# A hybrid attention and mixture-of-experts block on eight cores: q copied out of PSUM, another order around q, token rows fetched eight blocks ahead

## What was changed

What it does, part by part.

- **q leaves PSUM by a copy.** ACT copies each q tile to SBUF (`qraw`, two buffers, float32) right behind its square; `q_norm` reads the copy, and the PSUM bank is free when the copy is done (`act_qc`). `xr` gets a second buffer, and q_norm waits only for the rotation of two tiles ago.
- **Another order around q.** On PE the first q transposes come behind gates 2, the second behind gates 3; the first x transposes come ahead of branches 4. On ACT the copies of the transposes follow. On DVE q_norm of the second tile moves behind conv 1, and the second attention norm comes between conv 0 and conv 1.
- **Between the stages.** POOL clears the token buffers just ahead of the last scatter instead of behind the barrier, and the first weights are issued right behind the last scatter, ahead of the gather of the list.
- **Token rows ahead of weights.** POOL issues tokens(t+6) ahead of weights(t+5), and so without waiting for the down projection of block t-1.
- **Result slots.** The 2 x 4 large DVE operations that compute `yslot` ahead of stage two become 16 groups of three small ones, one group in every fourth block.

```diff
@@ PE
-                pq = bank(("q", i), "dve_qxn", 2 * i + 2)
+                pq = bank(("q", i), "act_qc", i + 1)
...
                 a_transposes(i1)
+                gates(it, 2)
                 q_transposes(n, 0)
-                gates(it, 2)
-                q_transposes(n, 1)
                 router(p)
                 branches(it, 0)
                 gates(it, 3)
+                q_transposes(n, 1)
...
+                x_transposes(it + 2, 0)
                 branches(it, 4)
-                x_transposes(it + 2, 0)
@@ ACT, q_square
                 e.activation(out=sq, in_=F_of[("q", i)][:, :], func=AF.Square).then_inc(sem["act_qsq"], 1)
+                if i >= 2:
+                    e.wait_ge(sem["dve_qxn"], 2 * (i - 2) + 2)
+                e.activation(out=qraw[i % 2], in_=F_of[("q", i)][:, :], func=AF.Copy).then_inc(sem["act_qc"], 1)
@@ DVE, q_norm and its place
                 e.wait_ge(sem["pool_qrs"], i + 1)
-                if i >= 1:
-                    e.wait_ge(sem["pool_qrope"], i)
                 if i >= 2:
+                    e.wait_ge(sem["pool_qrope"], i - 1)
                     e.wait_ge(sem["pe_qT"], i - 1)
-                q3 = F_of[("q", i)][:, :].rearrange("p (h d) -> p h d", h=8)
+                e.wait_ge(sem["act_qc"], i + 1)
+                q3 = qraw[i % 2].rearrange("p (h d) -> p h d", h=8)
...
                 h_norm(it + 2, 1)
+                conv(it, 0)
+                attn_norm(i1, 1)
+                conv(it, 1)
                 q_norm(n, 1)
-                conv(it, 0)
-                conv(it, 1)
-                attn_norm(i1, 1)
                 conv(it, 2)
                 conv(it, 3)
@@ DVE, between the stages and in the block loop
-            for c in range(2):
-                pick = yb[c].rearrange("p (i e) -> p i e", e=NE)
-                step(e.tensor_tensor(out=pick, in0=dall[:, c, :, None].broadcast_to([128, NT, NE]), in1=Fst[:, None, :].broadcast_to([128, NT, NE]), op=ALU.is_ge))
...
+            def slots(t):
+                if t % 4 == 1 and t // 4 < 16:
+                    c, i4 = t // 4 // 8, t // 4 % 8 * 4
+                    pick = dflat.rearrange("p (i e) -> p i e", e=NE)
...
+                slots(t)
@@ POOL
+                if it == NS:
+                    e.wait_ge(sem["pe_ac"], 8 * NS)
+                    for r in range(XR):
+                        ins = e.memset(xb[r], 0.0)
+                    ins.then_inc(sem["const_pool"], 1)
...
+            e.wait_ge(sem["pe_g"], 8 * NS)
+            for r in range(2):
+                e.wait_ge(sem["pc%d" % r], 16 * (NE // 2))
+            e.wait_ge(sem["dve_widx"], 1)
+            weights(0)
             e.wait_ge(sem["dve_row"], 1)
...
             for t in range(1, NB):
-                if t + NCH - 1 < NB:
+                if t == 1:
+                    tokens(XR)
+                tokens(t + XR)
+                if t + NCH - 1 >= XR:
                     weights(t + NCH - 1)
-                if t + XR - 1 < NB:
-                    tokens(t + XR - 1)
```

More of the change, by code:

```diff
@@ L194, in build_nc @@
         ksq = sq[:, 0:256].rearrange("p (j n) -> p j n", j=2)
-        xr = A.alloc(128, F32).rearrange("p (h c) -> p h c", h=8)
+        xr = [A.alloc(128, F32).rearrange("p (h c) -> p h c", h=8) for _ in range(2)]
         xg = A.alloc(128, F32).rearrange("p (h c) -> p h c", h=8)
@@ L200, in build_nc @@
         qkb = [A.alloc(512) for _ in range(2)]
+        qraw = [A.alloc(512, F32) for _ in range(2)]
         pT = [A.alloc(512) for _ in range(4)]
@@ L1342, in q_rope @@
                 rs_ = ropeS[:, i:i + 1, :]
-                step(e.tensor_tensor(out=xg, in0=xr, in1=qkg[:, None, 0:16].broadcast_to([128, 8, 16]), op=ALU.mult))
+                step(e.tensor_tensor(out=xg, in0=xr[i % 2], in1=qkg[:, None, 0:16].broadcast_to([128, 8, 16]), op=ALU.mult))
                 e.tensor_tensor(out=rt1.rearrange("p h (t c) -> p h t c", t=2), in0=xg.rearrange("p h (t c) -> p h t c", t=2), in1=rc.broadcast_to([128, 8, 2, 8]), op=ALU.mult)
@@ L1467, in tokens @@
                                      in_offset=bass.IndirectOffsetOnAxis(ap=tokidx[:, b:b + 1], axis=0), bounds_check=last_t, oob_is_err=False).then_inc(sem["dxb%d" % (t % XR)], 16)
[L1469 to L1471 removed]
             e.wait_ge(sem["const_pool"], 2)
+            e.wait_ge(sem["pe_g"], 8 * NS)
+            for r in range(2):
+                e.wait_ge(sem["pc%d" % r], 16 * (NE // 2))
+            e.wait_ge(sem["dve_widx"], 1)
             weights(0)
+            e.wait_ge(sem["dve_row"], 1)
+            for r in range(2):
+                e.wait_ge(sem["dtok%d" % r], 64 * (NS // 2))
+            e.indirect_dma_start(out=gtok.rearrange("p n c -> p (n c)"), out_offset=None, in_=tok_d.rearrange("(r n) c -> r (n c)", n=128),
+                                 in_offset=bass.IndirectOffsetOnAxis(ap=row_i[:, 0:1], axis=0), bounds_check=NE * 32 - 1, oob_is_err=False).then_inc(sem["dtokg"], 16)
+            e.wait_ge(sem["ph2"], 1)
             e.wait_ge(sem["dve_idx"], 1)
[L1475 removed]
+            tokens(0)
+            tokens(1)
+            weights(1)
+            for t in range(2, XR):
                 tokens(t)
[L1477 to L1481 removed]
                 weights(t)
             for t in range(1, NB):
[L1484 removed]
+                if t == 1:
+                    tokens(XR)
+                tokens(t + XR)
+                if t + NCH - 1 >= XR:
                     weights(t + NCH - 1)
[L1486 to L1487 removed]
             e.wait_ge(sem["dve_slot"], 1)
```

41 lines of the change are left out of this document (13 added, 28 removed).

## What the kernel has to compute

```python
def reference(x, ...):                       # x: (8, 4096, 1024) float32, DEPTH = 1
    h = rmsnorm(x, norm1_g)
    q, k, v, cb, cc, cx, g_attn, g_conv = split(h @ w_in)   # 512,128,128,512,512,512,1024,1024
    q = rmsnorm(q per head, q_norm_g); k = rmsnorm(k per head, k_norm_g)
    q, k = partial_rope(q), partial_rope(k)  # the first 16 of 64 columns of a head
    attn = windowed_gqa(q, k, v, sink)       # |i-j| <= 128, 8 heads on 2 kv heads
    conv = cb * conv3(cc * cx)               # three taps along the sequence, centred
    merged = sigmoid(g_attn) * (attn @ w_attn_proj) + sigmoid(g_conv) * (conv @ w_conv_proj)
    x = x + merged @ w_out
    h2 = rmsnorm(x, norm2_g)
    # 4 groups of 8 experts: best group, then the top 2 experts in it, gates from softmax
    return x + sum over the 2 chosen experts e of gate_e * ((silu(h2 @ w_gate[e]) * (h2 @ w_up[e])) @ w_down[e])
```

## The kernel as it stood

| what | before |
|---|---|
| median of 3 runs | 1915.88 us (1893.84 to 1948.75) |
| profiled execution, device time | 1896.92 us |
| its slowest core (core 6), span | 1895.1 us |
| spans of the eight cores | 1819.0 to 1895.1 us |
| PE busy | 1263.6 us, 67% |
| DVE, ACT, POOL busy | 838.0, 644.7, 700.7 us |
| DMA | 318.28 MB, mean 168 GB/s |
| HBM read, written | 389.99 MB, 143.16 MB |

### Profiler output for the unedited kernel

How to read it: one execution, slowest core, us unless ns; L and a number is a source line. 1 busy time by engine, 2 the same in 40 slices (tenths; PEclk the granted TensorE clock), 3 DMA queues, 4 the chain that set the end, 5 groups by cost and what they waited for, 6 DMA issues and landing times.

```text
span 1895.1 us, 34321 instructions; the slowest of 8 cores (1819.0 to 1895.1 us)
## 1 busy us (share of the span) xinstructions
PE 1263.6 (67%) x9756; PEld 854.7 (45%) x9858; DVE 838.0 (44%) x1888; ACT 644.7 (34%) x1262; POOL 700.7 (37%) x1035
## 2 busy tenths in 40 slices
PE   2578887788788788779778872466777776760000
PEld 2356666566566566657556651233333333330000
DVE  2235554545554555455455543333333333332445
ACT  1334543444444444444443331133333333330000
POOL 4333433433333443343243322433434343423343
PEclk8789999999899999999999986688988898995555
DMA  9998687876977977877786571897786986768999
GB/s 190 188 140 146 78 111 103 96 109 87 111 110 82 122 98 105 103 97 108 88 109 87 74 101 35 275 313 246 245 289 208 310 280 215 242 224 277 307 312 298
DMA packets 86595, 318.28 MB, mean 168 GB/s; under 512 B 21866, under 2 KB 25323, under 8 KB 80256
## 3 DMA queue, kind: packets, MB, share of 16 engines
q0 software_dynamic: 43328, 170.61, 45.7%
q1 hardware_dynamic: 38480, 128.70, 30.9%
q10 hardware_dynamic: 4608, 16.78, 2.2%
HBM read 389.99 MB, written 143.16 MB: 281 GB/s over the span
## 4 chain that ended last, share of the span: by engine, by line
PE 40%; DMA 24%; issue 11%; DVE 11%; POOL 7%; ACT 5%; another core or an unknown queue 1%; DVEq 1%; ACTq 0%; POOLq 0%; SPq 0%
DMA arena<-h_scr,arena 14%; PE ps L417 9%; DMA arena<-y_scr,arena 7%; PE ps L441 5%; PE ps L604 4%; PE ps L327 3%; PE ps L585 3%; PE ps L338 3%; POOL arena L1334 2%; PE ps L431 2%; DMA arena<-w_in 2%; PE ps L366 2%; PE ps L428 2%; ACT arena L707 2%; PE ps L307 1%
## 5 line engine op out<-in xcount | busy, mean ns | idle before, releaser
L417 PE MATMUL ps<-arena 128*128 128x256 bf16 x2048 | 271.3, 288 | 70.5 <-DVE arena L936 63.9
L417 PEld LDWEIGHTS ps<-arena 128*128 128x128 bf16 x2048 | 207.0, 103 | 111.7 <-issue 76.2
L1356 POOL TENSOR_TENSOR arena<-arena 128x256 bf16<-128x256 f32 x128 | 92.4, 727 | 379.4 <-DVE arena L992 345.2
L585 PE MATMUL ps<-arena 128*128 128x512 bf16 x749 | 201.7, 411 | 1.6 <-issue 0.7
L1457 POOL DMA_INDIRECT arena<-web_scr,arena x96 | 95.3, 992 | 273.8 <-PE ps L604 265.2
L744 ACT ACTIVATE arena<-ps 128x512 bf16<-128x512 f32 x128 | 76.3, 596 | 284.8 <-PE ps L417 228.7
L992 DVE SCALAR_TENSOR_TENSOR arena<-arena,ps 128x512 f32<-128x512 bf16 x128 | 87.6, 688 | 134.4 <-PE ps L431 128.9
L574 PE MATMUL ps<-arena 128*128 128x128 bf16 x768 | 65.7, 235 | 119.0 <-DMA arena<-h_scr,arena 117.3
L604 PE MATMUL ps<-arena 128*128 128x512 bf16 x364 | 109.8, 427 | 41.4 <-ACT arena L848 35.7
L327 PE MATMUL ps<-arena 128*128 128x256 bf16 x1024 | 126.8, 277 | 15.1 <-DMA arena<-w_in 14.4
L707 ACT ACTIVATE arena<-ps,arena 128x512 bf16<-128x512 f32 x188 | 124.9, 685 | 25.1 <-PE ps L366 19.8
(11 more groups left out here) (203 smaller groups left out, 2387.3 us busy)
## 6 DMA issues: line engine op xcount, KB each, us to landing
web_scr<-we_l POOLq DMA_DIRECT2D x32, 1536.0 KB
y_scr<-arena SPq DMA_DIRECT2D x96, 512.0 KB
arena<-x SPq DMA_DIRECT2D x64, 512.0 KB, 9.4
out<-arena SPq DMA_DIRECT2D x32, 512.0 KB
arena<-out SPq DMA_DIRECT2D x32, 512.0 KB, 27.7
out<-arena ACTq DMA_DIRECT2D x32, 512.0 KB, 9.2
h_scr<-arena SPq DMA_DIRECT2D x32, 256.0 KB
arena<-w_in POOLq DMA_DIRECT2D x3, 2048.0 KB, 67.9
```

What stands on the lines that cost most here:

```text
L417: ins = e.matmul(pg[:, half * 256:(half + 1) * 256], lhsT=Win[:, k, base + m * 128:base + (m + 1) * 128], rhs=hT[s % 2][:, k, :], start=(k ...
L585: ins = e.matmul(psb[1 + t % 2][:, :], lhsT=XT[t % 3][:, k, :], rhs=Wge[w][:, k, :], start=(k == 0), stop=(k == 7))
L1356: e.tensor_tensor(out=mergedT[:, m, :], in0=m12[m % 2][:, 0:256], in1=m12[m % 2][:, 256:512], op=ALU.add).then_inc(sem["pool_merge"], 1)
```

## Forecast, written ahead of the run

Bounds: PE's order and waits in stage one, poor PE/DMA overlap in stage two, DMA in stage three. 1896.9 - 99 - 6.6 - 76 = 1715, plus 5 for the median: 1720 us; own range 1690 to 1750, wider 1672 to 1800.

## On the chip

Faster: a run takes 5.4% less time than it did.

The changed kernel takes 1803.7 us (median of 10 executions) where the kernel before, beside it, takes 1890.0 (10): ratio 0.946, 95% interval 0.937 to 0.954, so 5.4% off, about 103 of the 1890 us. Measured once more in another comparison: 0.940 (0.931 to 0.950).

What follows compares the result with a forecast made beforehand.

Steps and rivals of the forecast that it cites:

- No wait on q: Stage one, PE: gates 0 and cb_proj 1 no longer wait for q_norm; gates 0 starts 5.9 us earlier.
- The wait at branches 0 on DVE's convolutions: Stage one: PE waits 1.5 to 2.5 us at branches 0's second half for DVE's last convolution.
- The term of 7.1 us per iteration: Stage one: net gain per iteration from the q copy and new order, bounded by 0 and 9 us.
- Fourteen iterations at that price: Stage one: 14 iterations gain 7.1 us each, 99 us; it = 0 loses its gain waiting for w_r.
- It fits, with 9 us left: Stage one: 51 us of DMA transfers per iteration fit the new period of 60.4 us.
- The shorter iteration meets the casts: Rival, chance 0.10: casts delay stores freeing x buffers, period stays 64, stage one gains 49 us, kernel 1770 us.
- Between the stages, -6.6: Behind the barrier: first token rows issued 7.6 us earlier, less 1 us allowed for weights ahead of the list gather.
- Stage two, -76: Stage two: token rows issued ahead cut it to 425 us, limited by DMA; bounds -62 to -139.
- DMA gives more: Rival, chance 0.12: stage two runs at PE's pace, 385 us, and the kernel takes 1680 us.
- Token waits become weight waits: Rival, chance 0.14: bursts of expert changes set stage two's pace, it loses only some 25 us; kernel 1771 us.
- The clock rival: Rival, chance 0.05: TensorE's granted clock falls as PE is packed over 90% in stage one; kernel near 1960 us.
- q_norm from SBUF: Stage one, DVE: q_norm reading SBUF instead of PSUM keeps its old 0.68 us.

Runs made afterwards that it cites:

- the five profiles: Profiles sharing the changed kernel's stage one: itself twice, its q part alone, list gather before first weights, later weight fetches dropped; later iterations 61.5 us on cores 0 to 3.
- the gather of the list first: Changed kernel with the first weights issued behind the barrier, after the gather of the scattered list; ratio 0.943 to the kernel before.
- the tap that took the ratio from 0.943 to 0.925: Changed kernel with the list gather ahead of the first weights, plus ACT's third convolution tap moved ahead of gate 1; ratio 0.925 to the kernel before.
- the casts late: Changed kernel with all 32 expert-weight casts issued behind stage one's last iteration; later iterations 60.9 us against 63.3; only stage one is to be read.

## Review

### Why the prediction was right or wrong, point by point

**No wait on q: right.** L417's and L406's waits on q_norm are gone, and in the free iteration gates 0 starts 5.4 us earlier relative to the iteration's start (33.3 to 28.0; I had 5.9, as the iteration that I read has 1.62 us of wait at cb_proj 1 and the free one 0.93).

**The wait at branches 0 on DVE's convolutions: right, 2.6 us** (I had 2; 3.0 at the longest). It is not new but longer: in the free iteration of before it is 0.84, last row below. What I missed is what it costs behind it. PE in the free iteration, before (it begins at 139.5):

```profile
165.98 1.94 PE L406 MATMUL ps<-arena 128*128 128x256 bf16 x16 [0.93 <-DVE arena L936]
...
172.83 3.56 PE L417 MATMUL ps<-arena 128*128 128x256 bf16 x16 [4.33 <-DVE arena L936]
...
184.31 0.60 PE L431 MATMUL ps<-arena 128*128 128x256 bf16 x4 [0.84 <-DVE arena L982]
```

And after (it begins at 137.4):

```profile
165.36 1.95 PE L418 MATMUL ps<-arena 128*128 128x256 bf16 x16
...
175.90 0.89 PE L432 MATMUL ps<-arena 128*128 128x256 bf16 x4 [2.61 <-DVE arena L986]
176.58 3.33 PE L418 MATMUL ps<-arena 128*128 128x256 bf16 x16
```

And the granted clock (third figure from the end) ahead of the wait, behind it, and 4 us later:

```profile
169.00:173.00 4.00, 4.00 (x54) 3.62 (x53) 3.20 (x8) 3.19 (x7) 1.89 (x6) 1.00 0.69 220
176.60:179.60 3.00, 3.00 (x16) 2.19 (x15) 0.69 (x1) 0.00 (x0) 0.72 (x1) 0.52 0.97 385
181.00:184.00 3.00, 3.00 (x30) 2.65 (x28) 2.22 (x8) 0.75 (x2) 0.72 (x1) 1.00 0.03 11
```

**The term of 7.1 us per iteration: mis-sized, it is 4.4.** Two things are missing in it. First, I credited 1.5 for the slow clock behind the old wait and let a wait of 2 us stand without one. The new wait costs the same: L432 takes 0.89 where it takes 0.60 at full clock, and the gates behind it 3.33 instead of 1.95, 1.7 us together. Second, L432 starts only 6.3 us earlier, not 7.3. DVE in the free iteration, after: h_norm, the first, third and fourth convolutions' first operations, the end of the fourth:

```profile
164.75 1.28 DVE L890 SCALAR_TENSOR_TENSOR arena<-arena 128x1024 bf16<-128x1024 f32 x1
166.29 0.48 DVE L983 SCALAR_TENSOR_TENSOR arena<-arena 128x256 f32<-128x256 bf16 x1 [0.26 <-ACT arena L732]
...
172.05 0.48 DVE L983 SCALAR_TENSOR_TENSOR arena<-arena 128x256 f32<-128x256 bf16 x1 [0.42 <-ACT arena L732]
...
175.33 0.43 DVE L986 TENSOR_TENSOR arena<-arena 128x256 bf16<-128x256 f32 x1 [0.17 <-DVE arena L984]
```

From the end of h_norm to the end of the last convolution it takes 9.7 us (166.03 to 175.76) where I had added up 8.9, and 0.68 of the difference are two waits for ACT's taps, of which I had the first down as there in time and the second not at all. 6.3 less the 1.7 and the 0.2 of the second q transposes, which I had, are the 4.4.

**Fourteen iterations at that price: only on core 6.** 14 x 4.4 = 62, and core 6 ends stage one 61 us earlier (1162.7 to 1101.4); but the mean over the cores of the five profiles is 50, since the later iterations gain 3.6 (66.3 to 62.7). That core 6 fits is luck. In it = 0 PE waits longer for w_r, as forecast (5.2 to 12.0 us); the iteration still fell from 68.2 to 64.8.

**"It fits, with 9 us left", of the casts: wrong.** The rival *The shorter iteration meets the casts* (0.10) came in part: its price was 3.5 us per iteration, measured 1.7 to 1.8. The casts of core 0 stand (1012.7 - 65.5) / 15 = 63.1 us apart, not the 58 to 61 I gave as its sign:

```profile
L1400 POOL DMA_DIRECT2D web_scr<-we_l x32: 527/592/685, 65.5 to 1012.7; - x32
```

**Between the stages, -6.6: right in the mean (-5.1 and -8.1), by luck, since two wrong terms cancel.** On core 6 of the first profile it is +1.5. The barrier of before, beside the earlier trace rows:

```profile
1184.03 0.07 DVE L1224 MEMSET arena<- 128x16 f32 x1 [0.90 <-DVE arena L1211]
```

Behind it the first transposes come 10.3 us sooner (1198.78 - 1184.03 against 1138.96 - 1134.49), not 7: the token rows are also there 3.6 us after their issue instead of 6.8, now that no weights are issued just ahead of them. With the gather of the list first, where weights stand ahead of them again, it is 6.8 once more (1126.52 - 1119.77). Ahead of it the 1 us I allowed for the gather behind the first weights is 4.4 or more, close to my bound of 5; on core 6 the gather takes 6.4 more, and the wait for the scatters 10.16 instead of 7.39.

**Stage two, -76: mis-sized, -52** in the mean (core 6: 501 to 455). Token waits fell from 101.3 to 16.7 us and weight waits came, both as I wrote; core 6, 1139 to 1594, beside the earlier trace rows:

```profile
PE ps L586 <- DMA arena<-web_scr,arena: 50.6, 16, 6.8
...
PE ps L575 <- DMA arena<-h_scr,arena: 16.7, 6, 5.7
```

The step that failed is the rate. From a stretch of 22 us at 371 GB/s and the 298 of stage three I took 425 us, 308 GB/s. Stage two runs at 293 on core 6 (290 to 307 over the cores), and its 439.7 us in the mean are what the sustained row gave (439). Its traffic, beside the earlier trace rows:

```profile
DMA packets 38107, 133.42 MB, mean 293 GB/s; under 512 B 14587, under 2 KB 14587, under 8 KB 33582
```

The rival *DMA gives more* is not borne out over this stretch. The 358 GB/s per core of the Trainium skill (DMA: Bandwidth & Descriptors, section "Where 436 GB/s comes from") are not reached over it either: the trace has 293. The DMA share of 0.90 meets my sign of "above 0.9" only just, if at all. *Token waits become weight waits* was right as to the releaser and wrong in price (25 us instead of 52).

**The clock rival: wrong, the clock rose,** from 0.95 to 0.97 in stage one and 0.89 to 0.93 in stage two.

**q_norm from SBUF:** cost at its old 0.68, it takes 0.68 (L940). Of the two sums of the Trainium skill (VectorE: DVE Perf Modes, the TRN2 errata) the second, 0.69 us, is the one that the trace agrees with.

**Sum.** By the measured terms: 50 (q, five profiles) + 5 to 8 + 52 = 107 to 110, against 103 measured. The forecast's three terms add up to 182; of the 79 that are missing 49 are stage one's and 24 stage two's.

### What to carry to other kernels

A wait that moves can take its slow clock with it, as here: a saving is only to be counted together with the clock behind the next wait. Take the period of a loop from an iteration that nothing disturbs and the disturbance from a run without its suspected cause, since a shorter period can meet traffic that the longer one hid. For transfers that fill a stage use the rate of the longest full stretch, not of the fastest; and before one engine's work ahead of a wait is made shorter, look for the wait inside that chain on the other engine, as with the tap that took the ratio from 0.943 to 0.925.

### What was not expected of the hardware

PE stalls of 2 to 7 us with no releaser ("issue", 31.5 us on core 6) are scattered over the gates. The trace has a DMA queue for instructions. Its traffic in the 4 us at a stall (PE is idle from 483.3 to 490.0, L396), and in a quiet 4 us, 497 to 501 (packets, MB, share of 16 engines):

```profile
q8 instruction: 1, 0.02, 5.6%
```

```profile
q8 instruction: 1, 0.02, 1.6%
```

One packet took 5.6% of 16 x 4 us = 3.6 us and the other 1.0. Of all such packets of the changed kernel between 135 and 1040 us (eight cores), 319 take under 1.3 us, and PE has a gap of over 3 us within 9 us of their start in 3% of the cases; 92 take over 2 us, and it has one in 25%. With the casts late, 41 of 504 packets take over 2 us instead of 92 of 489, and the gaps of over 2 us without a releaser sum to 9 us per core instead of 23 (4 in the kernel before). So code that arrives late behind data is a likely cause of the irregular iterations, and of what the casts cost. The kernel before has nearly as many of the slow packets, 77 of 470, so they alone do not make the gaps. It is a correlation: no run took the traffic away from the instruction queue alone, and the 2.9 us per iteration that stay without casts are unexplained.
